# Norm weights of block 0 on GpSimd half a sum later, and the low part of the first expert tile ahead of that sum

## What was changed

GpSimd's product of x of block 0 with the norm weights waits for `x_added` 7 (the first half of block 1 is summed) instead of 6 (block 0 is summed). On VectorE the fourth piece of the low part of the first expert tile moves from behind the half sum of block 1 and the reciprocal to ahead of both. Nothing else differs.

```diff
@@ GpSimd @@
             pool.wait_ge(gain_row_landed, 16)
-            for b, c0, n, added_so_far in ((0, 0, D, 6), (1, 0, 512, 7), (1, 512, 512, 9)):
+            for b, c0, n, added_so_far in ((0, 0, D, 7), (1, 0, 512, 7), (1, 512, 512, 9)):
                 pool.wait_ge(x_added, added_so_far)
                 pool.tensor_tensor(xn[:, b, c0:c0 + n], x[:, b, c0:c0 + n], gain_row[:, c0:c0 + n], ALU.mult).then_inc(rows_gained, 1)
@@ VectorE @@
             first_lo_piece(1)
             variance(6, 1, 1)
             first_lo_piece(2)
+            first_lo_piece(3)
             add_out(1, 1, [0])
             inverse(6, 1)
-            first_lo_piece(3)
```

## The program it belongs to

```python
def rms_norm(x, g):
    y = xf * lax.rsqrt(jnp.mean(jnp.square(xf), axis=-1, keepdims=True) + NORM_EPS)
    return (y * g).astype(x.dtype)

# layer 1
h = h + diff_mixer(rms_norm(h, od_norm_mix[i]), ...)         # ends with o @ w_out
h = h + moe_ffn(rms_norm(h, od_norm_ffn[i]), od_w_router[i], ...)

def moe_ffn(h, w_router, w_gate, w_up, w_down):
    logits = (h @ w_router).astype(jnp.float32)
    top_logit, top_idx = lax.top_k(logits, TOP_E)            # 2 of 8 experts
    ...
    for e in range(N_EXP):
        out = out + combine[..., e:e + 1] * swiglu(h, w_gate[e], w_up[e], w_down[e])
```

## The kernel as it stood

| what | value |
|---|---|
| time, median of 3 | 1418.24 us |
| the profiled execution: its own time, its span | 1417.83 us, 1416.0 us |
| PE, PEld, DVE, ACT, POOL busy, share of the span | 99%, 81%, 81%, 70%, 6% |
| chain that ended last | PE 95%, DVE 3%, issue 1%, ACT 1% |
| 437.0 to 442.4 us | PE busy 5.40 of 5.40 us, DVE 5.20 |
| 442.4 to 447.3 us | PE busy 3.29 of 4.90 us, DVE 4.87 |
| 447.3 to 454.3 us | PE busy 6.54 of 7.00 us, DVE 4.76 |
| 454.3 to 458.2 us | PE busy 3.88 of 3.90 us, DVE 1.64 |
| last product of the output projection ends (L1805) | 445.15 + 1.08 us |
| three conversions to xt_lo that read PSUM (L1594, 128x512) | 445.50, 1.87 us |
| x of block 0 complete; mean square of block 0 complete on ScalarE | 438.87; 439.87 + 0.18 us |
| ScalarE scales xn of block 0 (L834) | 444.97, 1.15 us |
| first product of the first expert | 458.18 us |
| granted TensorE clock | 1.00 in every stretch above |

### Its profile

One profiled execution on the slowest core, in us unless ns is written; L12 is line 12 of the kernel. 1 busy time (PEld: TensorE's weight loads), 2 busy tenths in 40 slices (PEclk: granted clock), 3 DMA queues, 4 the chain that ended last, 5 costly groups with the idle time before them and its releaser, 6 DMA issues.

```text
span 1416.0 us, 18622 instructions
## 1 busy us (share of the span) xinstructions
PE 1398.8 (99%) x6628; PEld 1149.5 (81%) x6628; DVE 1147.6 (81%) x1113; ACT 986.9 (70%) x968; POOL 82.1 (6%) x105
## 2 busy tenths in 40 slices
PE   9999999999999999999999999999999999999997
PEld 8777888888777888888888888888888888888886
DVE  6685555566688888988898888898889888889997
ACT  7564634445665877877877787787787778778876
POOL 2012000002103600000000000000000000000200
PEclk9999999999999999999999999999999999999999
DMA  9424855555243999999999999999999999999994
GB/s 344 150 91 148 328 192 179 178 195 191 90 144 126 346 388 387 389 388 387 389 388 387 379 380 388 386 366 387 386 374 382 387 371 382 388 380 364 389 386 154
DMA packets 218543, 440.15 MB, mean 311 GB/s; under 512 B 7406, under 2 KB 11680, under 8 KB 218496
## 3 DMA queue, kind: packets, MB, share of 16 engines
q1 hardware_dynamic: 214000, 424.61, 82.9%
q0 software_dynamic: 3472, 11.27, 2.2%
q10 hardware_dynamic: 1024, 3.67, 0.6%
HBM read 426.93 MB, written 12.59 MB: 310 GB/s over the span
## 4 chain that ended last, share of the span: by engine, by line
PE 95%; DVE 3%; issue 1%; ACT 1%; DMA 0%; SPq 0%; DVEq 0%; ACTq 0%
PE bank L1805 29%; PE bank L1800 29%; PE bank L1801 28%; PE bank L2433 2%; PE bank L1994 1%; PE bank L2055 1%; PE bank L2258 0%; PE bank L2393 0%; DMA raw<-in_ev_w_in_dram 0%; DVE key_mask L1289 0%; PE bank L2062 0%; PE bank L2071 0%; PE bank L2176 0%; PE bank L2278 0%; PE bank L1841 0%
## 5 line engine op out<-in xcount | busy, mean ns | idle before, releaser
L1106 DVE TENSOR_TENSOR w_lo<-raw,w_hi 128x2048 fp32r<-128x2048 f32 x335 | 760.4, 2289 | 101.2 <-ACT w_hi L508 100.5
L508 ACT ACTIVATE w_hi<-raw 128x2048 fp32r<-128x2048 f32 x336 | 643.1, 1919 | 152.9 <-PE bank L1805 152.7
L1800 PE MATMUL bank<-w_hi,xg_hi 128*128 128x512 f32 x896 | 353.6, 395 | 0.0
L1801 PE MATMUL bank<-w_hi,xg_lo 128*128 128x512 f32 x896 | 349.2, 390 | 0.0
L1805 PE MATMUL bank<-w_lo,xg_hi 128*128 128x512 f32 x896 | 240.0, 390 | 0.1
L1800 PE MATMUL bank<-w_hi,ht_hi 128*128 128x512 f32 x528 | 206.3, 391 | 0.0
L1801 PE MATMUL bank<-w_hi,ht_lo 128*128 128x512 f32 x528 | 205.6, 389 | 0.0
L1805 PEld LDWEIGHTS bank<-w_lo,xg_hi 128*128 128x128 f32 x896 | 168.1, 188 | 35.9 <-DVE w_lo L1106 0.5
L1801 PEld LDWEIGHTS bank<-w_hi,xg_lo 128*128 128x128 f32 x896 | 168.4, 188 | 33.7
L1800 PEld LDWEIGHTS bank<-w_hi,xg_hi 128*128 128x128 f32 x896 | 168.3, 188 | 33.7
L1800 PE MATMUL bank<-w_hi,xt_hi 128*128 128x512 f32 (+3 forms) x384 | 147.5, 389 | 0.7 <-ACT w_hi L569 0.6
(11 more groups left out here) (343 smaller groups left out, 1084.4 us busy)
## 6 DMA issues: line engine op xcount, KB each, us to landing
raw<-in_od_w_gate_e_dram SPq DMA_DIRECT2D x112, 1024.0 KB, 8.0
raw<-in_od_w_up_e_dram SPq DMA_DIRECT2D x112, 1024.0 KB, 8.6
raw<-in_od_w_down_e_dram SPq DMA_DIRECT2D x112, 1024.0 KB, 8.8
raw<-in_od_w_qkv_dram SPq DMA_DIRECT2D x12, 1024.0 KB, 5.2
raw<-in_ev_w_gate_dram SPq DMA_DIRECT2D x11, 1024.0 KB, 5.2
raw<-in_ev_w_up_dram SPq DMA_DIRECT2D x11, 1024.0 KB, 5.2
raw<-in_ev_w_down_dram SPq DMA_DIRECT2D x11, 1024.0 KB, 5.1
raw<-in_ev_w_in_dram SPq DMA_DIRECT2D x6, 1024.0 KB, 14.7
```

Of the source, the lines that this page charges most:

```text
L508: act.activation(w_hi[:, g % HL, :], raw[:, g % RAW, :], ACT.Copy).then_inc(hi_ready, 1)
L1106: dve.tensor_tensor(w_lo[:, g % HL, :], raw[:, g % RAW, :], w_hi[:, g % HL, :].bitcast(F32), ALU.subtract)\
L1800: pe.matmul(out_ap, l_hi, r_hi, start=first, stop=False)
L1801: pe.matmul(out_ap, l_lo, r_hi, start=False, stop=False)
```

## Expected

It took the serial stretch between the last attention product and the first expert tile as the bound, TensorE being gapless afterwards. Terms: 2.1 - 0.2 = 1.9 us off 1418.24, giving 1416.3 us, 8 times in 10 between 1415.8 and 1417.6.

## On the chip

Change in run time: -0.17%.

| | median | runs |
|---|---|---|
| before | 1418.38 us | 22, 1417.91 to 1419.86 |
| after | 1415.99 us | 22, 1415.61 to 1417.35 |

The ratio is 0.9983, with a 95% interval of 0.9976 to 0.9989: 2.4 us less, or 0.17% (0.11 to 0.24%), clear of the noise. The profiled execution's span fell from 1416.0 to 1414.2 us.

The account below looks back on a forecast made before the run.

Parts of the forecast that it names:

- VectorE is held by GpSimd: Stretch before the first expert tile: first two low pieces take 3.48 us together where a free one takes about 0.68.
- operations that read PSUM are not held: VectorE beside GpSimd: two PSUM-reading operations of 128x256 take 0.88 us in all; conversions after the change end by 444.5.
- strongest way to a slower kernel: GpSimd, working from 442.3 to 446.4, also holds PSUM-reading conversions; quarter sums start 1.0 us later, time 1419.2 us.
- TensorE's last output product ends 1.2 us earlier: Half sum follows at 441.5 instead of 442.99, TensorE hardly waits and ends its last output product near 445.0.
- the quarter sums start 2.1 us earlier: On VectorE, quarter sums start with TensorE's last product, at about 445.2 instead of 447.30.
- ScalarE gives 0.2 us back: Gain of block 0 ends at 445.1, ScalarE scales it for 1.15 us, its next conversion waits until 446.3.
- the rest only moves: The chain after the quarter sums (router, gather) only moves; TensorE is busy without a gap from about 458 us.

## Looking back

### Why the prediction was right, and where its steps were off

**The main cause.** GpSimd's product of block 0 with the norm weights no longer runs beside VectorE's first two low pieces, two subtractions of 128x512 with both inputs in SBUF. Before, they took 3.48 us together, because the second waited for GpSimd's 2.84 us; after, they take 1.29 us. With GpSimd's later wait alone the kernel took 1415.84 us against 1418.30 before on the same chip, which is the whole gain of the change (2.4 us). With the fourth piece moved alone it took 1417.88 us, not told from before. With GpSimd's product done twice in the kernel before it took 1420.88 us, and with GpSimd's products cut to 32 columns, which leaves out norm weights, 1416.10 us, as much as the full change within the noise.

Times below that are counted "from the anchor" are counted in each trace from the start of VectorE's second half sum of block 0 (438.18 us before, 438.64 after), the last step ahead of the change. A time that the prediction gave is carried to the trace after by adding 0.46 us.

**That VectorE is held by GpSimd: right.** It was read from one overlap in the trace before, and the doubled and the cut product bear it out from both sides (2.58 us more, 2.20 us less). The Trainium skill, page "SBUF — State Buffer", section "SBUF: two separate sides", states that a VectorE operation with two SBUF inputs and a GpSimd operation that reads SBUF lock one pair of ports, and that the one that starts first keeps it for the whole instruction. The traces agree: a piece that started 0.03 us after GpSimd took 1.81 us, one that started 0.04 us ahead took 0.69 us, and GpSimd's product then 2.92 us instead of 2.41.

**That operations that read PSUM are not held: right.** These are VectorE's conversions, which subtract xt_hi from a PSUM bank. That they would be held was the prediction's strongest way to a slower kernel. Before, three of 128x512 took 1.87 us with GpSimd idle. After the change two take 1.29 us, started at 442.70 with GpSimd at work from 442.69 for 4.91 us. With the fourth piece moved behind the first conversion, two took 1.27 us, again with a product of GpSimd beside them.

**That TensorE's last output product ends 1.2 us earlier: right.** From the anchor it ends after 8.05 us before (446.23) and after 6.78 us after (445.42): 1.27 us less.

**That the quarter sums start 2.1 us earlier: right, a little small.** These are the two VectorE sums of 128x256 that complete x of block 1. From the anchor they start 2.30 us earlier (9.12 to 6.82). TensorE's last product sets them now, as was said; but the prediction left 0.2 us between its end (445.0) and the sums (445.2), and they start 0.04 us after it (445.42 and 445.46).

**That ScalarE gives 0.2 us back: wrong, it gave back nothing.** The step let ScalarE scale xn of block 0 only when GpSimd's product had ended, 2.84 us after its start, so that ScalarE's next conversion would be late. But 2.84 us was a held duration: GpSimd started while VectorE's first piece still ran, and had to wait for it. Free, the product takes 2.41 us. ScalarE starts to scale at 445.13, where the forecast, carried to this trace, is near 445.6. It ends at 446.28 and then still waits 0.19 us for TensorE. So the term is 0. Even by the prediction's own numbers it is 0.1 us: ScalarE would be free at 446.29 (442.3 + 2.84 + 1.15), and its next conversion, which started 0.99 us after the quarter sums before (448.29 and 447.30), would start at 446.19. The sum is then 2.3 us where the prediction had 1.9. The two errors point the same way and do not cancel, and the measured time lies inside the range, near its fast end (1416.3 forecast, from 1415.8 to 1417.6; 1415.99 measured).

**That the rest only moves: right.** The gather of the first expert's rows starts 2.28 us earlier from the anchor. TensorE is busy 400.00 of 400.00 us from 500 to 900 us, before and after.

**What the prediction left in one lump.** It counted both edits together. The runs separate them: the place of the fourth piece adds nothing that was measured to the later wait (2.46 us less than before without the move, 1415.84 against 1418.30; 2.38 us less with it on another chip, 1415.97 against 1418.35). What it does is take away a close race. With the later wait alone the fourth piece started 0.04 us ahead of GpSimd's product. Where the piece is put 1.00 us behind GpSimd's start, it takes 1.96 us and the kernel 1416.88 us, 0.91 us more than the full change.

The lead of 0.04 us is made of start times that repeat from trace to trace. GpSimd's first product starts 0.82 to 0.84 us behind the start of the VectorE sum that releases it in all eight traces. Its second one, in the four traces where the half sum of block 1 releases it, starts 0.75 to 0.77 us behind. The fourth piece, in the four traces where it comes right after that half sum and the reciprocal, starts 0.78 to 0.80 us behind. So it comes after GpSimd's second product and ahead of the first one, and the later wait makes the first one its neighbour. Why the first starts later stays open, and so does whether the lead holds in every execution: one trace shows it, and one of its eleven times is 1417.43 us, but the full change has a 1417.35 among its 22.

### What to carry to other kernels

When a small operation of VectorE takes several times its usual time, look at what GpSimd runs at that moment, and whether the operation has both its inputs in SBUF. The cure needs no less work: put GpSimd's long products beside stretches of VectorE that read PSUM, and the pieces that work in SBUF ahead of GpSimd's start. A duration read where two engines hold each other contains a wait for whichever came second, and that can be true of both: here GpSimd's product was 0.43 us too long behind the first piece (2.84 against 2.41), and the second piece 2.2 us behind that product (2.88 against 0.69). So look for a free instance before using it in a sum.

### What the runs showed of the hardware that was not expected

The hold works in both directions and by single instructions. With GpSimd's product of block 0 done twice, the second product and VectorE's waiting piece alternated: the second piece ran between the two products. The profile has the second product start at 442.49 and the piece end at about 443.1, and that product took 2.80 us where a free one takes 2.41; only the third piece was held by it (2.77 us). A difference in the recorded starts of 0.02 to 0.04 us decided which of the two engines waited: 0.03 us behind GpSimd in the kernel before a piece took 1.81 us, 0.02 us behind with the doubled product 1.79 us, and 0.04 us ahead with the later wait alone 0.69 us.
